# A two-layer hybrid encoder step on one core: the order of TensorE's tiles and of two weight splits behind three norms

## The edit

In `down`, `ffn_in00` and `ffn_in10`, `gemm_rows` replaces `gemm_first`: TensorE takes tiles 0, 1 and 2 together over rows 0 to 7, then tile 3 over them, then chunks 4 and 5 (tiles 0 and 1) over rows 8 to 11 one after the other and over rows 12 to 15 together, then chunks 6 and 7. The matmul that sums the squares follows chunk 7 instead of chunk 6. The high and low splits of chunks 4 and 5, which stood at rows 10 and 13, stand together behind the group of row 11. VectorE makes h_lo of the group before between the scaling and the addition of a group, not behind the addition. In trip 1 of the feed-forward's first half, ScalarE evacuates tiles 2 and 3 of trip 0 ahead of `g_top(0, 0)`.

```diff
-        EARLY = [{}, {10: 4, 13: 5}, {10: 4, 13: 5}, {10: 4, 13: 5}]
+        EARLY = [(), (4, 5), (4, 5), (4, 5)]
+        SPLIT_ROW = 11
...
                 if k == 6:
-                    pe.wait_ge(x_summed, SUMS * (s + 1))
-                    pe.matmul(psum[STAT][:, 0:T], ones[:], ssx[:], start=True, stop=True).then_inc(n_sum, 1)
+                    row_sums(pe, s)
+
+        def row_sums(pe, s):
+            pe.wait_ge(x_summed, SUMS * (s + 1))
+            pe.matmul(psum[STAT][:, 0:T], ones[:], ssx[:], start=True, stop=True).then_inc(n_sum, 1)
+
+        def gemm_rows(pe, phase, s):
+            def some(rows, ks):
+                for kk in rows:
+                    pe.wait_ge(h_ready, KT * s + kk + 1)
+                    for k in ks:
+                        ch = Chunk(phase, 0, k)
+                        if kk == 0:
+                            pe.wait_ge(evacuated, tile_number(phase, 0, ch.tile) - 3)
+                        if kk == ch.start:
+                            pe.wait_ge(lo_done, ch.number + 1)
+                        mm = product(pe, psum[ch.tile][:, 0:T], ch, kk - ch.start, H_HI[:, kk, :], H_LO[:, kk, :],
+                                     kk == 0, kk == KT - 1)
+                        if kk == ch.start + ch.units - 1:
+                            mm.then_inc(chunk_done, 1)
+            some(range(0, UNITS), (0, 1, 2))
+            some(range(0, UNITS), (3,))
+            some(range(UNITS, KT - 4), (4,))
+            some(range(UNITS, KT - 4), (5,))
+            some(range(KT - 4, KT), (4, 5))
+            some(range(UNITS, KT), (6,))
+            some(range(UNITS, KT), (7,))
+            row_sums(pe, s)
...
# norm_act
-                    for k in rows:
-                        if k in EARLY[s]:
-                            split_hi(act, NORM_OF[s], 0, EARLY[s][k])
+                    if SPLIT_ROW in rows:
+                        for k in EARLY[s]:
+                            split_hi(act, NORM_OF[s], 0, k)
...
# norm_dve
-                    if c in EARLY[s]:
-                        split_lo(dve, NORM_OF[s], 0, EARLY[s][c])
...
+                if pre and g > 0:
+                    lower(g - 1)
                 dve.wait_ge(y_scaled, KT * (s - 1) + k0 + n)
                 dve.tensor_tensor(X[:, rows, :], X[:, rows, :], Y[:, rows, :], ALU.add).then_inc(x_ready, n)
-                if pre and g > 0:
-                    lower(g - 1)
+                if pre and g > 0 and SPLIT_ROW in range(groups[g - 1][0], k0):
+                    for k in EARLY[s]:
+                        split_lo(dve, NORM_OF[s], 0, k)
...
# ffn_act
+            early = half == 0 and isinstance(i, int) and i == 1
+            if early:
+                evac(0, 2)
+                hi(1)
+                evac(0, 3)
+                g_top(0, 0)
+                silu(0, 1)
+            elif prev:
                 g_top(i - 1, 0)
                 evac(i - 1, 2)
-            hi(1)
-            if prev:
+            if not early:
+                hi(1)
+            if prev and not early:
                 evac(i - 1, 3)
                 silu(i - 1, 1)
...
-            gemm_first(pe, "down", 2)
+            gemm_rows(pe, "down", 2)
...
-                        gemm_first(pe, f"ffn_in{layer}0", 2 * layer + 1)
+                        gemm_rows(pe, f"ffn_in{layer}0", 2 * layer + 1)
```

More of the change, by code:

```diff
@@ L276, in gemm_first @@
             for ch in (a0, a1):
-                if phase != IN:
-                    pe.wait_ge(evacuated, tile_number(phase, 0, ch.tile) - 3)
                 pe.wait_ge(lo_done, ch.number + 1)
```

## The program it belongs to

```python
x = x + rms_norm(m, norm_w[layer, 1])                 # m: the mixer's output
f, buf = conv_ffn(rms_norm(x, norm_w[layer, 2]), ...) # u = h @ w_in; causal conv of width 3;
                                                      # y = (silu(gate) * up) @ w_out
x = x + rms_norm(f, norm_w[layer, 3])
# next layer: down = rms_norm(x, norm_w[1, 0]) @ w_down
```

## Baseline

| | before |
|---|---|
| time, median of 3 runs | 2703.89 us (2703.53 to 2704.15) |
| profiled execution: time, span | 2704.65 us, 2702.7 us |
| granted TensorE clock, mean | 0.993 |
| TensorE matmul busy | 2652.8 us (98%) |
| VectorE busy | 1759.1 us (65%) |
| ScalarE busy | 1300.6 us (48%) |
| GpSimd busy | 412.0 us (15%) |
| chain that ended last | TensorE 94%, VectorE 4%, ScalarE 1% |

### One profiled run, no edit

One profiled execution on the slowest core, in us unless ns is written; L12 is line 12 of the kernel. 1 busy time (PEld: TensorE's weight loads), 2 busy tenths in 40 slices (PEclk: granted clock), 3 DMA queues, 4 the chain that ended last, 5 costly groups with the idle time before them and its releaser, 6 DMA issues.

```text
span 2702.7 us, 55248 instructions
## 1 busy us (share of the span) xinstructions
PE 2652.8 (98%) x19742; PEld 2636.6 (98%) x19742; DVE 1759.1 (65%) x2892; ACT 1300.6 (48%) x2173; POOL 412.0 (15%) x792
## 2 busy tenths in 40 slices
PE   8999999999999999999999999999999999999997
PEld 8999999998999999999999999999999999999997
DVE  7787878847766634676644855548766535666644
ACT  6556566545444433444444566545444433444443
POOL 1111111100322100222200000001322101222200
PEclk9999999999999999999999999999999999999999
DMA  6444444443554555544455422344554555545553
GB/s 224 134 150 138 137 141 138 131 155 127 177 165 163 161 166 164 168 162 167 153 173 167 148 90 81 118 160 133 171 166 161 163 164 166 170 158 169 159 168 116
DMA packets 122671, 413.57 MB, mean 153 GB/s; under 512 B 13856, under 2 KB 20160, under 8 KB 122592
## 3 DMA queue, kind: packets, MB, share of 16 engines
q1 hardware_dynamic: 114480, 406.37, 46.8%
q10 hardware_dynamic: 7056, 3.21, 0.4%
q0 software_dynamic: 1056, 2.92, 0.3%
HBM read 406.97 MB, written 5.48 MB: 153 GB/s over the span
## 4 chain that ended last, share of the span: by engine, by line
PE 94%; DVE 4%; ACT 1%; issue 1%; DMA 0%; POOL 0%; SPq 0%; DVEq 0%; ACTq 0%
PE bank L229 30%; PE bank L231 29%; PE bank L230 29%; DVE w_lo L223 1%; DVE X L1112 1%; DVE Y L1109 1%; PE bank L793 1%; PE bank L1654 1%; DVE h_lo L1096 1%; PE bank L752 1%; PE bank L794 0%; ACT w_hi L216 0%; PE bank L759 0%; DVE Y L1126 0%; PE bank L1659 0%
## 5 line engine op out<-in xcount | busy, mean ns | idle before, releaser
L229 PE MATMUL bank<-h_hi,w_hi 128*128 128x288 f32 (+1 forms) x4208 | 1269.7, 302 | 28.2 <-DVE h_lo L1096 12.4
L223 DVE TENSOR_TENSOR w_lo<-raw,w_hi 128x1024 fp32r<-128x1024 f32 (+2 forms) x786 | 955.9, 1226 | 468.2 <-ACT w_hi L216 467.2
L230 PE MATMUL bank<-h_lo,w_hi 128*128 128x288 f32 (+1 forms) x4208 | 1253.5, 298 | 0.0
L231 PE MATMUL bank<-h_hi,w_lo 128*128 128x288 f32 (+1 forms) x4208 | 1250.0, 297 | 0.0
L216 ACT ACTIVATE w_hi<-raw 128x1024 fp32r<-128x1024 f32 (+2 forms) x786 | 808.0, 1037 | 864.0 <-PE bank L231 854.4
L229 PEld LDWEIGHTS bank<-h_hi,w_hi 128*128 128x128 f32 x4208 | 793.8, 189 | 34.6 <-issue 26.7
L231 PEld LDWEIGHTS bank<-h_hi,w_lo 128*128 128x128 f32 x4208 | 796.9, 189 | 0.2
L230 PEld LDWEIGHTS bank<-h_lo,w_hi 128*128 128x128 f32 x4208 | 795.5, 189 | 0.7
L1272 POOL TENSOR_TENSOR ext<-yt,small 128x256 f32<-128x256 f32 x176 | 212.2, 1206 | 1511.5 <-ACT yt L1167 1033.9
L229 PE MATMUL bank<-g_hi,w_hi 128*128 128x288 f32 x1408 | 416.8, 296 | 0.0
L230 PE MATMUL bank<-g_lo,w_hi 128*128 128x288 f32 x1408 | 415.5, 295 | 0.0
(11 more groups left out here) (250 smaller groups left out, 2051.2 us busy)
## 6 DMA issues: line engine op xcount, KB each, us to landing
raw<-in_w_fi SPq DMA_DIRECT2D x352, 512.0 KB, 3.9
raw<-in_w_hi_in SPq DMA_DIRECT2D x128, 512.0 KB, 4.1
raw<-in_w_fo SPq DMA_DIRECT2D x128, 512.0 KB, 3.6
raw<-in_w_fo SPq DMA_DIRECT2D x64, 384.0 KB, 3.5
raw<-in_w_ho SPq DMA_DIRECT2D x32, 512.0 KB, 4.1
raw<-in_w_mo SPq DMA_DIRECT2D x32, 512.0 KB, 3.8
raw<-in_w_down SPq DMA_DIRECT2D x18, 512.0 KB, 4.4
raw<-in_w_ukv SPq DMA_DIRECT2D x16, 512.0 KB, 3.7
```

The lines of the kernel that those rows point to most:

```text
L223: dve.tensor_tensor(w_lo[:, ch.slot, 0:n], raw[:, ch.slot, 0:n], w_hi[:, ch.slot, 0:n].bitcast(F32), ALU.subtract).then_inc(lo_done, 1)
L229: pe.matmul(out, w_hi[:, ch.slot, w], rhs_hi, start=start, stop=False)
L230: pe.matmul(out, w_hi[:, ch.slot, w], rhs_lo, start=False, stop=False)
L231: return pe.matmul(out, w_lo[:, ch.slot, w], rhs_hi, start=False, stop=stop)
```

## A guess before measuring

The prediction took the kernel as TensorE-bound nearly everywhere (busy 2652.8 of 2702.7 us); 2 x 0.4 + 1.9 = 2.7 us slower, minus a little for VectorE's tighter order, gave 2706.3 us, range 2701.8 to 2709.0.

## Measured

Run time stayed within half a per cent, up by 0.19%.

| | before | after |
|---|---|---|
| time, median | 2703.89 us (2703.08 to 2704.30, 18 runs) | 2708.57 us (2707.82 to 2710.65, 18 runs) |
| profiled execution: time, span | 2704.65, 2702.7 us | 2708.55, 2706.7 us |
| TensorE matmul busy | 2652.8 us | 2650.2 us |
| VectorE busy | 1759.1 us | 1758.4 us |

The changed kernel takes 1.0019 times as long, 95% interval 1.0012 to 1.0026: 4.7 us slower. TensorE was not busier; it waited more, and work behind two of its waits ran at the lower clock, where before it ran at the full one. Over the whole span the mean granted clock did not fall: it was 0.993 before and is 0.995 after in the profiled executions. So what counts is where the low clock lies. Thirteen of the 18 times lie between 2707.8 and 2708.9 us, five between 2710.1 and 2710.7.

A forecast was written before the change was run, and what follows sets the result against it.

The forecast's parts named there:

- The gain of TensorE in the rows: Rows behind each norm: a third tile fills 0.62 us of gaps, about six more matmuls, some 0.8 us gained per norm.
- the way to a faster kernel: Rows of each norm: denser rows restore full clock up to 3 us earlier, row sum correspondingly earlier, giving about 2701.5 us.
- The sum later by 2 us because of its place behind the eighth chunk: Row-sum matmul of each norm: moved behind one more chunk of 3.2 us, it comes about 3.2 - 1.1 = 2 us later.
- about 1 us of slack: VectorE before the row sum: two splits now precede row 15, but the sum still has about 1 us to spare.
- VectorE's tighter order: VectorE's changed order of work: claimed to take a little off the 2.7 us slowdown.
- The earlier evacuations of tiles 2 and 3 give back 1.3 to 1.6 us: Chain behind norms 1 and 3: evacuations moved forward let GpSimd scale tile 2 sooner, recovering about 1.3 to 1.6 us.
- The net of the feed-forward gates, 0.1 to 0.7 us each: Awaited low split behind norms 1 and 3: 2 us shift less the evacuations' gain, 0.1 to 0.7 us slower, twice.
- The `down` stage loses 1.9 us: Behind norm 2: nothing moves forward, statistic and chunk eight's splits meet TensorE with almost no slack, about 1.9 us lost.
- 2 x 0.4 + 1.9 = 2.7 us: Whole kernel: two feed-forward losses of 0.4 us plus the down stage's 1.9 us make 2.7 us slower.

## Looking back

### Why the prediction had the sign but missed the size

**What happened.** The change made the kernel 4.7 us slower (2703.89 to 2708.57 us, ratio 1.0019, 1.0012 to 1.0026). Behind each of the three norms (norm 1, 2 and 3, in order of time; the `down` stage is behind norm 2) TensorE must at one point wait for a low weight split, which ends a serial chain over ScalarE and VectorE that starts with the sum, the matmul that sums the squares; this point is called the gate. The main cause is that the change made the idle pieces in front of two of these gates longer, and TensorE's clock fell behind them: some 3.0 us of the loss is low clock and 1.6 us is later gates. With spare matmuls put behind the sum, 24 in `down` and 12 behind the other two norms, and nothing else changed, the kernel took 2705.62 us and the clock stayed at 1.00 at all three gates; 1.55 us over before were left. The low clock costs by its place more than by its amount: the mean granted clock of the whole span was 0.993 before and 0.995 after.

**The gain of TensorE in the rows: real, larger than predicted, and worth nothing.** The prediction gave 0.8 us per norm and held that the first row would come no sooner and that the low clock would remain; it named an earlier return of the clock only as the way to a faster kernel. The first row came a little sooner: the idle time in front of it was 3.45 instead of 3.71 us. TensorE arrived at the gate in the feed-forward 1.33 us earlier (43.43 instead of 44.76 us behind the norm's own matmul) and waited there 2.19 instead of 0.72 us.

In the profiled execution the clock also returned earlier: in the first 7 us of the rows behind norm 1 TensorE made 42 matmuls instead of 25, at a mean granted clock of 0.78 instead of 0.53. That this is the work of the denser rows is not shown. The kernel with the 24 and 12 spare matmuls has the same code up to there and was as dense (busy 6.97 of 7 us), and made 32 matmuls at 0.57: seven more than before at nearly the same clock, where the prediction said about six. Nor did it make the kernel faster: two kernels with the same 12 spare matmuls behind norm 1, at mean clocks of 0.77 and 0.57 in these rows, came to the gate 44.53 and 44.55 us behind the norm's matmul. The Trainium skill, "TensorE: Matmul & The Clock Gate", section "What's actually happening", says that the throttled state is the default and that activity releases it. The trace agrees as far as it goes: in the changed kernel the clock was at 0.50 behind the 3.45 idle us in front of the rows and at 1.00 again, with TensorE busy, before the 7 us were over.

**The sum later by 2 us because of its place behind the eighth chunk: it was 1.5 us, and the late squares alone would have made most of it.** The sum ran 32.70 instead of 31.22 us behind the norm's matmul. The prediction said that VectorE's squares would have about 1 us of slack, and it took a little off the loss for VectorE's tighter order. They had 0.33 us: they ended at 32.37 us instead of 31.16, as VectorE now waits for ScalarE for 0.33 us before the splits at row 11, for 0.61 us before h_lo of the last rows and for 1.00 us before the low splits behind row 15. With the sum put back behind the seventh chunk, TensorE waited 2.76 us for the squares and the sum ran only 0.3 us earlier. With the old order of VectorE and ScalarE put back the squares were in time again, but TensorE starved for chunk 5, and the kernel took 2714.88 us. What the place alone would cost, with the squares in time and TensorE not starved, no run shows.

**The earlier evacuations of tiles 2 and 3 give back 1.3 to 1.6 us: right.** From the sum to the gate it was 14.26 us before and 12.92 after, 1.34 us less. Alone in the kernel before they made it 2.3 us faster (2701.76 against 2704.07 us).

**The net of the feed-forward gates, 0.1 to 0.7 us each: right, at its low end.** Measured 0.14 and 0.12 us. The terms as predicted, 2 us less 1.3 to 1.6, give 0.4 to 0.7; it came out lower because the sum was later by 1.5 us only.

**The `down` stage loses 1.9 us: mis-sized, and half of the loss was missing.** The awaited split came 1.36 us later, not 1.9. But the terms of the prediction ended with that split. Behind the 3.43 us of idle time in front of it the clock fell to 0.50, and the matmul that stands right behind that chunk came 1.51 us later still. Behind norm 3, 2.20 us of idle time did the same and cost 1.49 us, where the gate itself had moved by 0.12. With the split of chunk 8 (the ninth) and the evacuation of tile 0 moved ahead of the statistic, the idle piece shrank to 0.32 us, this stage won 4.65 us, and the kernel took 2702.37 us; in its profiled execution the low clock behind norm 3 was missing too, which is 1.5 us more.

**The step that failed** is therefore the addition "2 x 0.4 + 1.9 = 2.7 us", which counted idle time once, as delay, and gave no term to the clock behind it. The prediction read a stall of 3.9 us followed by the low clock in its own rows, and it forecast about 2 us of new waiting in the `down` stage without asking what the clock would do behind it. The corrected sum is 0.14 + 1.36 + 0.12 for the gates and 1.51 + 1.49 for the clock, 4.6 us, against 4.7 between the medians. The two profiled executions are 3.9 us apart, as the one of the changed kernel is 0.7 us ahead already at the first norm, in front of everything that was edited. Two smaller faults: the 0.3 us that it took off for VectorE's order had no source, where VectorE in fact came later; and its way to a faster kernel, 2701.5 us, lies outside its own range.

**What stays open.** The dip, the low clock behind an idle piece, does not follow from the length of an idle piece alone: it came behind 1.84 us in `down` with twelve spare matmuls, and not behind 2.19 us behind norm 1 in the changed kernel, nor behind 2.19 us behind norm 3 where the earlier stage was shorter, nor behind 3.43 us in `down` with the old order of VectorE and ScalarE. Every reading of the clock at a gate is of one profiled execution per kernel; that the dips lie there in most of the others too rests on the medians, which fell by 2.95 us when the idle pieces were filled. A dip more in some executions would fit the five slower ones among the 18 (about 2 us above the rest), but no profile caught one of those, so that is argued, not shown.

### What to carry to other kernels

Before making the engine that bounds a kernel faster in one stretch, find the next point where it waits for a serial chain of other engines, and measure that chain from a fixed mark: if the point does not move, the gain turns into idle time.
